# Loading the next expert's chunk counts inside TensorE's chunk loop

## What was changed

The two register loads for an expert move into the chunk loop of the expert ahead of it, between `turn_picked` and `down`, and are done again in each of its chunks. In the outer loop's round this holds for the second and third expert; the first one's counts are loaded at the head of the round. The waits for the three weight matrices go from ahead of the chunk loop to the head of its body, so that they are made in every chunk.

```diff
+                def counts(at):
+                    return (pe.value_load(STEPI[0:1, 1, at], min_val=0, max_val=NFURTHER),
+                            pe.value_load(STEPI[0:1, 2, at], min_val=0, max_val=NCHUNK - 1))
+
-                def expert(e, p, n):
+                def expert(p, n, held, then=None):
                     W = []
                     for j in range(3):
                         where, landed, before = place(l, p, j)
-                        W.append(where.rearrange("p (k n) -> p k n", k=(8, 8, 4)[j]))
-                        pe.wait_ge(landed, before + 16 + (0 if n is None else 16 * (n + (p == 0))))
-                    if n is None:
-                        extra = pe.value_load(FURTHER[0:1, 0:1], min_val=0, max_val=NFURTHER)
-                        first = 0
-                    else:
-                        extra = pe.value_load(STEPI[0:1, 1, bass.ds(e, 1)], min_val=0, max_val=NFURTHER)
-                        first = pe.value_load(STEPI[0:1, 2, bass.ds(e, 1)], min_val=0, max_val=NCHUNK - 1)
+                        W.append((where.rearrange("p (k n) -> p k n", k=(8, 8, 4)[j]), landed,
+                                  before + 16 + (0 if n is None else 16 * (n + (p == 0)))))
+                    extra, first = held
                     with pe.Fori(0, extra + 1) as j:
                         c = first + j
-                        gate_and_up(S, c, W[0], W[1])
+                        for _, landed, count in W:
+                            pe.wait_ge(landed, count)
+                        gate_and_up(S, c, W[0][0], W[1][0])
                         pick(S, c + 1)
                         turn_h(S, c)
                         turn_picked(S, c + 1)
-                        down(S, c, W[2])
+                        if then is not None:
+                            held = counts(then)
+                        down(S, c, W[2][0])
                     mark(expert_used)
+                    return held
...
-                expert(0, 0, None)
+                expert(0, None, (pe.value_load(FURTHER[0:1, 0:1], min_val=0, max_val=NFURTHER), 0))
                 pe.wait_ge(steps_ready, l + 1)
                 with pe.Fori(0, NE // SETS) as n:
-                    for p in (1, 2, 0):
-                        expert(SETS * n + (p or SETS), p, n)
+                    held = counts(bass.ds(SETS * n + 1, 1))
+                    held = expert(1, n, held, bass.ds(SETS * n + 2, 1))
+                    held = expert(2, n, held, bass.ds(SETS * n + 3, 1))
+                    expert(0, n, held)
```

## The computation

```python
h = jax.nn.silu(jnp.einsum('td,edf->tef', x, wg)) * jnp.einsum('td,edf->tef', x, wu)
h = h * combine[..., None].astype(h.dtype)      # zero for experts not chosen
return jnp.einsum('tef,efd->td', h, wd)
# x: (288, 1024); wg, wu: (16, 1024, 512); wd: (16, 512, 1024); all float32
```

## Baseline

| view | value |
|---|---|
| median time | 1340.78 us |
| the profiled execution | 1333.24 us, span 1331.6 us |
| TensorE (PE) busy | 1145.9 us, 86% of the span |
| VectorE / ScalarE / GpSimd busy | 31% / 20% / 17% |
| DMA over the span | 360.33 MB, mean 271 GB/s |
| the chain that ended last | PE 58%, DMA 19%, DVE 11%, issue 6% |
| chunks in the two layers (count of L2121's ACTIVATE) | 52 |

### One profiled run, no edit

The page is one execution under the profiler, slowest core; times in us unless marked ns, Lnnn a source line. Parts: engine busy times, 40 slices in busy tenths (PEclk is TensorE's granted clock), DMA queues, the critical chain, the costliest instruction groups (busy, mean ns, idle before and its releaser), DMA issues.

```text
span 1331.6 us, 27226 instructions
## 1 busy us (share of the span) xinstructions
PE 1145.9 (86%) x10758; PEld 756.2 (57%) x10759; DVE 415.9 (31%) x1144; ACT 265.5 (20%) x541; POOL 227.6 (17%) x399
## 2 busy tenths in 40 slices
PE   6998797999998979998868999999989699998860
PEld 4677555576765745555435676667756355555430
DVE  0016562723142362222112301512432722222116
ACT  1013732112230231111101312111410411111101
POOL 2003995000000001222212100000000012222232
PEclk9999998999999989999888999999999899999985
DMA  9746879943368739799999901715679187999972
GB/s 330 262 127 190 237 220 339 388 171 126 127 233 336 288 109 421 302 403 423 425 423 391 329 0 36 284 38 215 248 273 387 73 358 308 400 393 393 425 314 80
DMA packets 102625, 360.33 MB, mean 271 GB/s; under 512 B 9639, under 2 KB 11703, under 8 KB 94362
## 3 DMA queue, kind: packets, MB, share of 16 engines
q1 hardware_dynamic: 89986, 332.68, 65.4%
q0 software_dynamic: 12432, 26.51, 5.6%
q10 hardware_dynamic: 144, 0.28, 0.1%
HBM read 341.48 MB, written 18.38 MB: 270 GB/s over the span
## 4 chain that ended last, share of the span: by engine, by line
PE 58%; DMA 19%; DVE 11%; issue 6%; ACT 3%; SPq 1%; POOLq 1%; POOL 1%; DVEq 0%; ACTq 0%
PE acc L730 37%; DMA by_slot<-feats 10%; PE psS L730 8%; DMA ring<-in_w_exp_down 5%; PE psV L730 4%; PE psN L730 3%; DVE feats L1454 2%; DMA feats<-in_w_exp_down 2%; PE acc L1036 2%; PE acc L845 1%; DMA ring<-in_w_in_even 1%; DMA arena<-by_slot,arena 1%; ACT arena L1332 1%; PE psN L1143 1%; ACT feats L2111 1%
## 5 line engine op out<-in xcount | busy, mean ns | idle before, releaser
L730 PE MATMUL acc<-feats,ring 128*128 128x288 f32 x1280 | 316.7, 410 | 11.3 <-DMA ring<-in_w_in_even 4.4
L730 PEld LDWEIGHTS acc<-feats,ring 128*128 128x128 f32 x1280 | 245.3, 192 | 81.3 <-issue 10.3
L2235 POOL DMA_DIRECT2D by_slot<-feats x208 | 103.8, 499 | 515.0 <-DVE feats L1844 289.2
L730 PE MATMUL psS<-ring,feats 128*32 128x256 f32 x2176 | 135.9, 406 | 37.0 <-issue 37.0
L730 PEld LDWEIGHTS psS<-ring,feats 128*32 128x32 f32 x2176 | 74.6, 117 | 87.8 <-issue 50.7
L730 PE MATMUL psS<-arena,feats 128*32 128x256 f32 x1408 | 91.1, 409 | 22.6 <-issue 22.1
L1332 ACT ACTIVATE arena<-acc 128x1024 f32<-128x1024 f32 (+6 forms) x86 | 65.4, 781 | 113.5 <-PE acc L730 35.2
L2121 ACT ACTIVATE feats<-psS 64x256 f32<-64x256 f32 x52 | 19.6, 377 | 328.2 <-PE psS L730 328.2
L730 PE MATMUL psN<-arena,feats 128*32 128x256 f32 (+1 forms) x1360 | 83.5, 379 | 1.5 <-DVE feats L1763 1.5
L1836 DVE TENSOR_TENSOR feats<-feats,psS 64x256 f32<-64x256 f32 x52 | 22.1, 425 | 193.5 <-ACT feats L2121 191.6
L730 PEld LDWEIGHTS psS<-arena,feats 128*32 128x32 f32 x1408 | 46.5, 117 | 57.0 <-issue 33.7
(11 more groups left out here) (344 smaller groups left out, 1243.3 us busy)
## 6 DMA issues: line engine op xcount, KB each, us to landing
ring<-in_w_exp_gate SPq DMA_DIRECT2D x22, 2048.0 KB, 14.7
ring<-in_w_exp_up SPq DMA_DIRECT2D x22, 2048.0 KB, 18.8
ring<-in_w_exp_down SPq DMA_DIRECT2D x22, 2048.0 KB, 23.7
arena<-in_w_exp_gate SPq DMA_DIRECT2D x10, 2048.0 KB, 14.9
arena<-in_w_exp_up SPq DMA_DIRECT2D x10, 2048.0 KB, 18.8
feats<-in_w_exp_down SPq DMA_DIRECT2D x10, 2048.0 KB, 23.7
ring<-in_cache_k SPq DMA_DIRECT2D x64, 256.0 KB, 3.0
ring<-in_cache_v SPq DMA_DIRECT2D x64, 256.0 KB, 3.1
```

The source lines that it names most:

```text
L730: return pe.matmul(out, lhsT, rhs, start=first, stop=last)
L2235: pool.dma_start(by_slot[rows, 256 * q:256 * q + 256], YS[32 * q:32 * q + 32, at]).then_inc(S.stored, 16)
```

## On the chip

The kernel now needs 1.3% more time.

The changed kernel takes 1356.83 us (median, 1354.62 to 1361.66) against 1342.36 us of the kernel before: a ratio of 1.0128 with a 95% interval of 1.0097 to 1.016, so it is slower by 13 to 21 us. The profiled execution took 1357.01 us, span 1355.4 us.

The account below looks back on a forecast made before the run. Full DMA engines were taken to bound the kernel from about 560 to 711 us. About 15 us gained at boundaries cancels about 15 lost in chunks; the last experts' 3 us remain: 1338 us, 1330 to 1347 (8 in 10).

Parts of the forecast that it names:

- What a pair of loads costs: Register loads on TensorE's queue: 0.45 us for each load, 0.9 for two, estimated from waits of 1.28 and 1.72 us.
- What the turning covers: Ahead of the down product, 0.44 us of turning covers the loads; some 33 chunks lose about 0.45 us each, about 15 us.
- What comes back at the boundaries: Between experts, the loads leave two of three boundaries, 10 in each layer: 20 x 0.75, about 15 us of TensorE.
- the last experts: Last expert of each layer: loads done while its weights arrive, 1.72 falls to about 0.3, 3 us in all.
- The prediction's way to slower: In the chunks: a load stops TensorE 1 us per chunk, only a third of the loss hidden: 1350 us; no own chance.
- What the full DMA engines hide: From about 560 to 711 us, DMA share 1.01: TensorE's pace matters there only for what follows the last transfer.

## Review

### Why the prediction was wrong

- **What a pair of loads costs: the step that failed.** The prediction priced a load at 0.45 us, 0.9 for two, by the difference of two waits, one behind a VectorE step with one load and one behind a transfer with two. These were not the same wait but for a load. By its own rows a pair is 1.3 us: the trace of the changed kernel has one from 496.2 to 497.5, and making the loads twice lengthened the stop by 1.29 us a chunk. The trace of the kernel before had it too: one load ahead of the first expert ran from 484.8 to 485.5, and the pair behind the late transfer from 711.5 to 712.9, so that what the two waits held beside the loads differed (about 0.6 and 0.3 us).
- **What the turning covers: too much.** The prediction let all 0.44 us of the turning hide the loads. The stop measured behind it is 1.1 us, so only about 1.3 - 1.1 = 0.2 us is hidden. A stop of 0.45 us in some 33 chunks, 15 us, was forecast; measured are 34.1 us in 31 chunks.
- **What comes back at the boundaries: right in size.** 15 us for twenty boundaries and 3 us for the last experts were forecast; the gate product's waits fell by 19.4 us in all, and by 14.8 (57.4 to 42.6) with the loads moved to where the down product did not stop. The last expert of the first layer started 0.13 us after its weights instead of 1.72, that of the second 0.24 instead of 1.82; but there the gate and up product then took 6.31 us instead of 5.35, so 1.0 of the 1.6 us went back. With the loss twice the forecast, the two no longer cancel.
- **What of it reaches the end.** The experts became 3.6 and 4.6 us longer, 8.2 in all, where TensorE's products wait 14.7 us more; 4.5 us of this came back as products at a higher granted clock. The prediction's way to slower had this right in kind, a stop of 1 us a chunk and 1350 us, and took it for unlikely; it lacked the stretch between the layers.
- **What the full DMA engines hide: less than said.** The prediction said that where the DMA engines are full, TensorE's pace matters only for what comes after the last transfer. But a transfer into a set starts only when TensorE has marked the set used, and these starts came later: the first layer's last weights landed at 717.60 us instead of 711.46. Of these 6.1 us the experts' later start is 0.9; less the 1.6 us that the last expert gained behind its weights, that is the 3.6 us by which they grew.
- **The stretch between the layers: not foreseen.** The changed kernel ran it, with the same instructions, at a lower granted clock (0.95, 0.72, 0.95 and 0.75 in four pieces, against 1.00, 1.00, 1.00 and 0.86) and 14.8 us longer in the two traces; of the difference of the medians some 6 us lie outside the experts. With loads in the first layer's chunks alone the time was 1354.5 us and this stretch 361.0 us; but a kernel without any load in a chunk, delayed once, also had 359.5 us in its trace. By the medians less the experts' lengths, an estimate, the rest of the program took 889.1 us in the changed kernel and 892.7 with the loads in the first layer's chunks alone, against 883.0 in the kernel before and 884.0 with the delay. What sets the clock there stays open.
- **The main cause** of the slower time is the two register loads in each chunk, placed where TensorE has nothing to wait for and little to do meanwhile: a stop of 1.1 us in each of 31 chunks. Shown from three sides: with the loads taken out of the chunks and the waits left in, the kernel took 1337.0 us; with as many loads moved into the two places where TensorE waits for VectorE and ScalarE anyway, 1336.8 us; with the loads made twice, 1389.0 us; the changed kernel took 1356.8 us. That removes the whole loss, though only 8.2 of the 14.5 us stand in the experts themselves. Moving the weight waits into the loop is no part of it.

### What to carry to other kernels

Here a register load stopped TensorE in the order of the program: find a place where the engine waits for another one anyway, and look in the chain of waits whether the work behind the load was waiting or running back to back. What is done once per expert and moved into a loop is paid per turn of the loop: here 20 boundary gaps of about 0.8 us were exchanged for 31 stops of 1.1 us. Price a step where it stands alone, by its own rows on the queue, not by the difference of two waits that end in different ways.

### What the runs showed of the hardware

A register load on TensorE's queue is a read of 0.30 us, but with its register arithmetic and range test two of them in a row take 1.3 us, 0.65 each, and two pairs add up in line (stops of 34.1 us in 31 chunks with one pair, 74.1 with two). The Trainium skill, in "DMA: Bandwidth & Descriptors", section "Latency and other measured facts", gives a `tensor_load` a floor of about 600 ns. The read itself is shorter here by its own rows, so the measurement decides; 0.65 us for a whole load is near that figure.

The granted clock of identical stretches differs from kernel to kernel and from run to run. One piece of work took 14.5 us at 1.00, the full 2.4 GHz, and 18.5 us at a mean of 0.72, that is in part at the lower level of 1.2 GHz; in both traces TensorE had been busy for 18.4 of the 18.9 us ahead of it. The executions of the unchanged kernel spread from 1329.22 to 1354.15 us. The Trainium skill, in "TensorE: Matmul & The Clock Gate", section "What's actually happening", says that the number of slow products varies from run to run of one kernel with the phase at its start. The executions here vary from run to run as well; whether for that reason, no run here shows.
